# Seven products of block sums in place of eight in 3 of 8 k-pairs of an FFN's gate and up

**Profile.** How to read it: one execution, slowest core, us unless ns; L and a number is a source line. 1 busy time by engine, 2 the same in 40 slices (tenths; PEclk the granted TensorE clock), 3 DMA queues, 4 the chain that set the end, 5 groups by cost and what they waited for, 6 DMA issues and landing times.

```text
span 2476.3 us, 31158 instructions
## 1 busy us (share of the span) xinstructions
PE 2467.1 (100%) x11338; PEld 2051.8 (83%) x11338; DVE 1347.2 (54%) x1604; ACT 1150.2 (46%) x1383; POOL 0.4 (0%) x5
## 2 busy tenths in 40 slices
PE   9999999999999999999999999999999999999999
PEld 7888888888888887888888888888888888888887
DVE  5555555554546665656655545555555555545455
ACT  5444444443435665455454444354444444434343
POOL 0000000000000000000000000000000000000000
PEclk9999999999999999999999999999999999999999
DMA  7666666666666654666644666666666666666665
GB/s 245 188 190 191 186 189 190 189 191 192 188 187 194 180 161 128 194 181 184 188 120 129 194 195 190 190 180 195 186 187 194 187 188 188 192 193 189 192 191 166
DMA packets 186051, 456.97 MB, mean 185 GB/s; under 512 B 14632, under 2 KB 16624, under 8 KB 185968
## 3 DMA queue, kind: packets, MB, share of 16 engines
q1 hardware_dynamic: 185520, 455.52, 62.5%
q10 hardware_dynamic: 448, 0.34, 0.0%
HBM read 453.70 MB, written 2.10 MB: 184 GB/s over the span
## 4 chain that ended last, share of the span: by engine, by line
PE 99%; DVE 0%; DMA 0%; ACT 0%; issue 0%; SPq 0%; ACTq 0%
PE ps L367 45%; PE ps L387 16%; PE ps L389 16%; PE ps L388 16%; PE ps L480 1%; PE ps L397 1%; PE ps L496 1%; PE ps L405 1%; PE ps L507 0%; PE ps L630 0%; DMA raw<-in_w_gate 0%; PE ps L742 0%; DVE wl L1112 0%; ACT wh L761 0%; DVE vd L1217 0%
## 5 line engine op out<-in xcount | busy, mean ns | idle before, releaser
L1112 DVE TENSOR_TENSOR wl<-raw,wh 128x1024 fp32r<-128x1024 f32 x864 | 1056.3, 1225 | 1041.1 <-ACT wh L761 1034.1
L761 ACT ACTIVATE wh<-raw 128x1024 fp32r<-128x1024 f32 x864 | 914.3, 1060 | 1246.4 <-PE ps L389 678.1
L387 PE MATMUL ps<-wh,hT 128*128 128x512 f32 x1664 | 651.8, 392 | 2.5 <-DVE hT L1132 1.8
L389 PE MATMUL ps<-wh,hT 128*128 128x512 f32 x1664 | 648.3, 390 | 0.0
L388 PE MATMUL ps<-wl,hT 128*128 128x512 f32 x1664 | 648.1, 390 | 0.0
L367 PE MATMUL ps<-wh,hT 128*128 128x512 f32 (+1 forms) x1536 | 415.0, 388 | 1.2 <-DVE om L1244 1.0
L387 PEld LDWEIGHTS ps<-wh,hT 128*128 128x128 f32 x1664 | 312.7, 188 | 67.1 <-DVE hT L1132 2.0
L389 PEld LDWEIGHTS ps<-wh,hT 128*128 128x128 f32 x1664 | 312.7, 188 | 65.3
L388 PEld LDWEIGHTS ps<-wl,hT 128*128 128x128 f32 x1664 | 312.9, 188 | 63.6
L367 PEld LDWEIGHTS ps<-wh,hT 128*128 128x128 f32 x1536 | 283.5, 188 | 57.5 <-issue 1.2
L367 PE MATMUL ps<-wl,hT 128*128 128x512 f32 (+1 forms) x768 | 234.5, 387 | 0.0
(11 more groups left out here) (202 smaller groups left out, 1216.8 us busy)
## 6 DMA issues: line engine op xcount, KB each, us to landing
raw<-in_w_in SPq DMA_DIRECT2D x208, 512.0 KB, 3.7
raw<-in_w_gate SPq DMA_DIRECT2D x176, 512.0 KB, 3.7
raw<-in_w_up SPq DMA_DIRECT2D x176, 512.0 KB, 3.7
raw<-in_w_down SPq DMA_DIRECT2D x176, 512.0 KB, 4.4
raw<-in_w_o SPq DMA_DIRECT2D x32, 512.0 KB, 4.2
raw<-in_w_ple_gate SPq DMA_DIRECT2D x32, 512.0 KB, 4.6
raw<-in_w_br_mla SPq DMA_DIRECT2D x16, 512.0 KB, 4.6
raw<-in_w_br_dil SPq DMA_DIRECT2D x16, 512.0 KB, 3.8
```

Of the source, the lines that this page charges most:

```text
L387: pe.matmul(ps[:, b0 + t, :], xh, wh[:, s, c], start=first, stop=False)
L389: mm = pe.matmul(ps[:, b0 + t, :], xl, wh[:, s, c], start=False, stop=last)
L761: act.activation(wh[:, j % SLOTS, :], raw[:, j % SLOTS, :], ACT.Copy).then_inc(hi_ready, 1)
L1112: dve.tensor_tensor(wl[:, j % SLOTS, :], raw[:, j % SLOTS, :], wh[:, j % SLOTS, :].bitcast(F32), ALU.subtract).then_inc(lo_ready, 1)
```

**Old kernel.**

- device time, median of 3: 2476.46 us (2476.12 to 2476.49)
- time of the profiled execution: 2478.16 us
- its span: 2476.3 us
- granted TensorE clock, mean: 0.999
- TensorE matmul, busy: 2467.1 us (100%), 11338 instructions
- TensorE weight load, busy: 2051.8 us (83%)
- VectorE, busy: 1347.2 us (54%)
- ScalarE, busy: 1150.2 us (46%)
- DMA: 456.97 MB, mean 185 GB/s

**Task.**

```python
D_MODEL, SEQ, D_FF = 2048, 256, 5632

def swiglu(h, wg, wu, wd):
    return (jax.nn.silu(h @ wg) * (h @ wu)) @ wd

x = x + 0.5 * swiglu(rmsnorm(x, g_ffn1), w1_gate, w1_up, w1_down)
...          # input projection, two attention branches, merge, output projection
x = x + 0.5 * swiglu(rmsnorm(x, g_ffn2), w2_gate, w2_up, w2_down)
x = x + sigmoid(rmsnorm(x, g_ple) @ w_ple_gate) * (p @ w_ple_proj)
```

**Change tried.** In turns 1 to 9 of each FFN the units of gate and up alternate. For the k-pairs 1, 3 and 5 of such a turn, the token blocks by k-blocks (A) times the k-blocks by (gate, up) (B) is a 2 x 2 by 2 x 2 product of blocks; it is computed with seven products of block sums in place of eight. The sums of A (`FH`, `FL`) are made once for each FFN, in turn 0. The sums of B (`sums`) are made by VectorE from the raw units, rounded by ScalarE into `TH`, and VectorE takes `TL`, each in two halves. Four products go to banks of their own (`b1` to `b1 + 3`) and are added to the others behind the turn (`first_ends`, `turn_ends`). Sigmoid and two multiplications become Silu and one. The turned activations are copied out raw (`aR`); three of their eleven chunks are split in the last turn, eight inside the first half of down. All loops over turns are unrolled.

```diff
+        aR = at("aR", 44 * KB, [P, KF, S])
+        FH, FL = at("FH", 0, [P, 4, 3, P], F32R), at("FL", 6 * KB, [P, 4, 3, P], F32R)
+        sums, ends = at("sums", 12 * KB, [P, 4, BANK]), at("ends", 20 * KB, [P, 4, BANK])
+        TH, TL = at("TH", 28 * KB, [P, 4, BANK], F32R), at("TL", 36 * KB, [P, 4, BANK], F32R)
+        whole_x, forms = at("whole_x", 28 * KB, [P, 3, 2, S]), at("forms", 36 * KB, [P, 4, 3, P])
...
+        FAST_TURNS, FAST_PAIRS = range(1, FFN_TURNS - 1), (1, 3, 5)
+        def fast(n):
+            m, v = divmod(n, FFN_BODY)
+            return n < FFN_TURNS * FFN_BODY and m in FAST_TURNS and v // 2 in FAST_PAIRS
+        def fasts(f, m, index=0):
+            return (f * len(FAST_TURNS) + m - 1) * len(FAST_PAIRS) + index
+        def free_bank(m):
+            return 0 if m % 2 else 4
...
+                        n = m * FFN_BODY + v
+                        p, w = (v // 2, (w_gate, w_up)[v % 2]) if m in FAST_TURNS else (v % 8, (w_gate, w_up)[v // 8])
+                        before = n - SLOTS
+                        square(u0 + n, v, w, 2 * p, m * BANK, 2 if before >= 0 and fast(before) and before % 2 == 0 else 1)
 
...
-                with pe.Fori(1, FFN_TURNS) as i:
-                    pe.wait_ge(gs_ready, PRIMED + f * T * FFN_TURNS + i * T)
-                    for j in range(KD // 2):
-                        if j == 2:
-                            pe.wait_ge(am_ready, PRIMED + f * T * FFN_TURNS + i * T)
-                            pe.wait_ge(a_ready, PRIMED + f * FFN_TURNS + i - 1)
-                            turn_blocks(gs, 6, a_turned)
-                        square_unit(u0 + i * FFN_BODY + j, j, 2 * j, hTh, hTl, 0, KD)
-                    for j in range(KD // 2):
-                        square_unit(u0 + i * FFN_BODY + KD // 2 + j, j, 2 * j, hTh, hTl, 4, KD)
-
-            def down(u0, hi, lo, K, r, ready, before, after, last_turn):
-
-
-                pe.wait_ge(ready, PRIMED + before)
+                for m in range(1, FFN_TURNS):
+                    if m in FAST_TURNS:
+                        fast_turn(u0, f, m)
+                last_of_turns(u0, f)
+            def last_of_turns(u0, f):
+                m = FFN_TURNS - 1
+                pe.wait_ge(a_raw, f * FFN_TURNS + m - 1)
+                pe.wait_ge(g1_free, (f + 1) * len(FAST_TURNS))
+                for j in range(FFN_BODY):
+                    if j == 4:
+                        pe.wait_ge(am_ready, T * (f * FFN_TURNS + m))
+                        pe.wait_ge(ends_ready, 2 * (f + 1) * len(FAST_TURNS))
+                        turn_blocks(gs, 2, a_turned)
+                    square_unit(u0 + m * FFN_BODY + j, j, 2 * (j % 8), hTh, hTl, 6 - 2 * (j // 8), KD)
+            def fast_turn(u0, f, m):
+                u, b0, b1 = u0 + m * FFN_BODY, free_bank(m), free_bank(m + 1)
+                if m == 1:
+                    pe.wait_ge(sig_ready, T * (f * FFN_TURNS + 1))
+                else:
+                    pe.wait_ge(a_raw, f * FFN_TURNS + m - 1)
+                for p in range(KD // 2):
+                    if p == KD // 2 - 1:
+                        pe.wait_ge(am_ready, T * (f * FFN_TURNS + m))
+                        pe.wait_ge(g1_free, f * len(FAST_TURNS) + m)
+                        turn_blocks(gs, b1, a_turned)
+                    if p == FAST_PAIRS[0]:
+                        pe.wait_ge(forms_ready, f + 1)
+                        if m == 1:
+                            pe.wait_ge(ups_out, f + 1)
+                        else:
+                            pe.wait_ge(ends_ready, 2 * (f * len(FAST_TURNS) + m - 1))
+                    if p in FAST_PAIRS:
+                        fast_pair(u + 2 * p, 2 * p, p, FAST_PAIRS.index(p), b0, b1, fasts(f, m, FAST_PAIRS.index(p)))
+                    else:
+                        square_unit(u + 2 * p, 2 * p, 2 * p, hTh, hTl, b0, KD)
+                        square_unit(u + 2 * p + 1, 2 * p + 1, 2 * p, hTh, hTl, b0 + 2, KD)
+            def fast_pair(n, j, p, index, b0, b1, count):
+                s, s1, ka, kb = j % SLOTS, (j + 1) % SLOTS, 2 * p, 2 * p + 1
+                first, last = index == 0, index == len(FAST_PAIRS) - 1
+                def product(bank, x, w, start, stop):
+                    (xh, xl), (yh, yl) = x, w
+                    pe.matmul(ps[:, bank, :], xh, yh, start=start, stop=False)
+                    pe.matmul(ps[:, bank, :], xh, yl, start=False, stop=False)
+                    return pe.matmul(ps[:, bank, :], xl, yh, start=False, stop=stop)
+                def block(k, t):
+                    return hTh[:, k, t * P:(t + 1) * P], hTl[:, k, t * P:(t + 1) * P]
+                def form(a):
+                    return FH[:, a, index, :], FL[:, a, index, :]
+                def weights(slot, c):
+                    return wh[:, slot, c * BANK:(c + 1) * BANK], wl[:, slot, c * BANK:(c + 1) * BANK]
+                def summed(a):
+                    return TH[:, a, :], TL[:, a, :]
+                S1, S3, S2, S4 = (form(a) for a in range(4))
+                T1, T3, T2, T4 = (summed(a) for a in range(4))
+                pe.wait_ge(lo_ready, n + 1)
+                product(b0, block(kb, 0), weights(s, 1), False, False)
+                product(b1, block(ka, 0), weights(s, 0), first, last).then_inc(unit_done, 1)
+                pe.wait_ge(lo_ready, n + 2)
+                product(b0 + 2, S4, weights(s1, 1), False, False).then_inc(unit_done, 1)
+                pe.wait_ge(TL_ready, 2 * count + 1)
+                product(b1 + 2, S3, T3, first, last)
+                product(b1 + 3, S1, T1, first, last)
+                pe.wait_ge(TL_ready, 2 * count + 2)
+                product(b1 + 1, S2, T2, first, last)
+                product(b0 + 1, block(kb, 1), T4, False, False).then_inc(fast_done, 1)
+            def down(u0, hi, lo, K, r, ready, blocks, last_turn):
                 for half in range(2):
                     for k in range(K):
                         if half == 0 and k == 3:
                             last_turn()
-                        if half == 0 and k == K - 4:
-                            pe.wait_ge(ready, PRIMED + after)
+                        if half == 0 and k % 4 == 0:
+                            pe.wait_ge(ready, PRIMED + blocks + k // 4 + 1)
                         if half == 1 and k == 6:
                             pe.wait_ge(res_ready, PRIMED + 4 * (r - 1) + 2)
                             turn(res, LEFT, 0)
                         wide_unit(u0 + half * K + k, k, k, hi, lo, 4 * half, UNIT, K)
 
...
+                for n in range(FFN_TURNS * FFN_BODY):
+                    m, v = divmod(n, FFN_BODY)
+                    target = n + SLOTS
+                    if fast(target) and target % 2:
+                        half_split(u0 + target, target)
+                        sums_high(fasts(f, target // FFN_BODY, FAST_PAIRS.index(target % FFN_BODY // 2)))
+                    else:
+                        ahead(u0 + n, n)
+                    if m == 0:
+                        entry(2 * f, v)
+                        if f == 0 and v == KD // 2 - 2:
+                            act.wait_ge(gains_turned, 2)
+                            act.activation(gcol[:, KD:], ps[:, 7, 0:3 * KD + NG + 2], ACT.Copy).then_inc(gcol_ready, 1)
+                        if v == 12:
+                            act.wait_ge(forms_raw, f + 1)
+                            act.activation(FH[:, :, :, :], forms[:, :, :, :], ACT.Copy).then_inc(forms_hi, 1)
+                    if m in FAST_TURNS:
+                        if v == 2 * FAST_PAIRS[-1] + 1:
+                            act.wait_ge(fast_done, fasts(f, m + 1))
+                            act.activation(ends[:, 0, :], ps[:, free_bank(m + 1), :], ACT.Copy).then_inc(p1_out, 1)
+                        if v == FFN_BODY - 3:
+                            turned_out(f, m - 1, free_bank(m + 1))
+                        if v == FFN_BODY - 1:
+                            act.wait_ge(ends_ready, 2 * (f * len(FAST_TURNS) + m) - 1)
+                            silu(f, m, [ends[:, t, :] for t in range(T)])
+                    else:
...
+                            silu(f, m, [ps[:, 6 + t if m else t, :] for t in range(T)])
+                        if m == 0 and v == FFN_BODY - 1:
+                            act.wait_ge(unit_done, u0 + n + 1)
+                            act.activation(ends[:, 2:4, :], ps[:, 4:6, :], ACT.Copy).then_inc(ups_out, 1)
+                        if m and v == 4:
+                            turned_out(f, m - 1, 2)
+                        if m and v in (5, 8, 11):
+                            chunk_high(f, v // 3 - 1)
+            def half_split(n, j):
+                s = j % SLOTS
+                act.wait_ge(raw_in[s], 16 * (n // SLOTS + 1))
+                act.wait_ge(unit_done, n - (SLOTS - 1))
+                act.activation(wh[:, s, BANK:UNIT], raw[:, s, BANK:UNIT], ACT.Copy).then_inc(hi_ready, 1)
+            def sums_high(count):
```

(184 more changed lines are left out.)

37 lines of the change are left out of this document (16 added, 21 removed).

**After the run.**

| | before | after |
|---|---|---|
| device time, median | 2476.47 us | 2439.50 us |
| span of the profiled execution | 2476.3 us | 2437.9 us |
| matmul instructions | 11338 | 11176 |
| VectorE, busy | 1347.2 us (54%) | 1627.9 us (67%) |
| ScalarE, busy | 1150.2 us (46%) | 1268.9 us (52%) |

The account below looks back on a forecast made before the run. The prediction took TensorE to bound the kernel throughout: 2476.5 us, less 36.7 us for matmuls removed, plus 2 us for small waits, gives 2441.8 us, with a range of 2438.5 to 2453.0 us.

Parts of the forecast that it names:

- The bound: Whole kernel: TensorE bounds it throughout, with the chain of waits 99% PE.
- What goes: Changed pairs on TensorE: 21 matmuls for 24, 162 fewer in all at 0.2267 us each, 36.7 us saved.
- What is added: VectorE in a changed turn: about 38 us of work against about 42.5 us of TensorE; ScalarE stays far below.
- The eight splits of activations: Down projection: the eight splits moved there fit in VectorE's idle 1.5 us per unit.
- 2 us for small waits: TensorE at the closing sums, the first sums and the entries of turns 1 and 10: 2 us added for small waits.
- The tight places: Closing sums about 1 us ahead of the next turn's first changed pair; first sums about 2 us ahead of turned blocks.
- The way to the other side: VectorE's serial round per turn: some 4 us more handovers make TensorE wait about 2 us in 18 turns, ending at 2476 us.

**Why the prediction was right.**

The prediction was 2441.8 us, 2438.5 to 2453.0 us; measured 2439.5 us.

**The bound.** It said that TensorE bounds the kernel throughout. It did and does: the matmul side is busy 100% of the span on both sides, and the chain that ended last is 99% TensorE. The granted clock was 0.999 before and 1.0 after, the 2.4 GHz level.

**What goes.** It counted 162 matmuls fewer at 0.2267 us each, 36.7 us. The main cause of the measured 37.0 us is just this. The instructions fell from 11338 to 11176, a changed turn from 44.41 to 42.37 us, and a changed pair takes 4.76 us for its 21 matmuls. With one product of each changed pair issued twice, and so the count of before, the kernel took 2476.32 us against 2476.28 us of the kernel before, with every other part of the change in place. The Trainium skill, "TensorE: Matmul & The Clock Gate", section "Back-to-back issue gap", puts isolated matmuls of 512 columns at the full clock 518 cycles or about 216 ns apart, and a sustained stream of weight loads and matmuls, which is what runs here, about 131 ns apart. By these two figures of the page the gain would have been estimated at 35.0 or at 21.2 us. The traces show 226.7 ns for these float32r matmuls with a weight load ahead of each, so the measurement decides.

**What is added.** It gave VectorE about 38 us of work in a turn of about 42.5 us and forecast that it would keep ahead. Measured: 88% busy, 37.5 us of 42.37. With the block sums made 8 columns wide, VectorE fell to 61% and the time stayed at 2439.44 us. ScalarE was far below, as forecast (168.71 of 295 us, 57%). The eight splits of activations moved into the down projection fit, as forecast: at the line that its matmuls share with the other wide products TensorE waits 1.2 us in all, for other tiles, as much as before.

**The term that was off: 2 us for small waits.** There were none. TensorE is nowhere held at a changed pair, at the turned blocks or at the entries of turns 1 and 10, and the time without VectorE's sums is the same. Without this term the sum is 2439.8 us. The measured time lay only 1 us above the low end of the range for that reason.

**The tight places.** It named the closing sums (the two additions that complete a turn's gate and up), about 1 us ahead of the next turn's first changed pair, and the first sums (the three that empty the banks of the separate products), about 2 us ahead of the turned blocks. The trace shows 0.72 and 1.36 us: the right places, each margin some 30% narrower than forecast. One step of VectorE is longer than I took it: an operation that waits for the one just before it starts some 0.12 us later. At the closing sums two such waits in the block sums ahead of them come to 0.24 us of the missing 0.28. At the first sums it was something else: with the block sums 8 columns wide they had 1.95 us, so nearly all of the missing 0.64 us comes from splits ahead of them that the full block sums, or the loads behind these, make late.

**The way to the other side.** It said that some 4 us more of handovers in VectorE's serial round (block sums, their rounding, closing sums) would cost TensorE about 2 us a turn, and end at 2476 us. That was a true rival, kept off only by the margins: with one more 1024-wide operation (about 1.14 us) in each changed pair, 3.4 us a turn, the kernel took 2477.6 us, 2.1 us more for each of the 18 turns. Summed over the first FFN's timeline, that is for a turn 0.66 us late at the turned blocks for the first sums, 0.50 at the next turn's first changed pair for the closing sums, 0.50 at the low parts of the block sums, 0.20 at the low part of the half split, and some 0.5 us of slow restarts. So the round that was named is only a part. The largest wait is the one for the first sums, and the chain to it runs through the loads: a changed pair's two slots of `raw` are loaded anew only behind the half split that follows its block sums, the load takes 4.42 us, and ScalarE waits for it. Already in the changed kernel ScalarE waits 40.2 us for loads between 145 and 440 us, where it waited for none before; the prediction does not name this path, and the margins kept it off TensorE. With one such operation a turn, ahead of the closing sums, it took 2450.1 us: 1.14 us of VectorE against a margin of 0.72 us cost 0.63 us a turn (43.00 against 42.37 us), of which 0.10 us is the handover and 0.12 us the slow restart. With the operation in every changed pair VectorE was still idle for 9% of the stretch in which TensorE had to wait for it, so its busy share does not set the limit. For the closing sums, what counts is the stretch from the end of a turn's last unit but one on TensorE, through the split of the unit that takes its slot, the block sums and the closing sums, to the first changed pair of the next turn.

**Left open.** Whether closing sums put ahead of the block sums would widen the margin was not tried, nor a fourth changed pair; by my estimate a fourth would not fit: the rows give VectorE about 6.6 us of starts in a changed pair against 2.3 us in a plain one, so 4.3 us more a turn, and 3.4 us more already took the whole gain.

**What to carry to other kernels.**

Where one engine is busy for all of the span and nothing else holds it, a change is worth the instructions that it takes from that engine, times their start-to-start distance in the trace, and work on the others is free up to a point. That point is not their busy share: find where the bounding engine next needs a result, and read the time between that result's end and the need; here the smallest such margin was 0.72 us, less the 0.10 us of handover, at 67% busy. A busy share of 88% inside the stage, against 67% over the span, was the warning.

**What the runs showed of the hardware.**

A VectorE operation that waits for its own predecessor's result starts later than one that does not. Timeline of VectorE in the changed kernel, the three block sums (the second and the third wait for the one before) and the half split behind them (which does not):

```profile
195.93 1.22 DVE L1352 TENSOR_TENSOR sums<-raw 128x1024 f32<-128x1024 f32 x1
197.18 0.69 DVE L1354 TENSOR_TENSOR sums<-raw,sums 128x512 f32<-128x512 f32 x1
197.91 0.69 DVE L1355 TENSOR_TENSOR sums<-raw,sums 128x512 f32<-128x512 f32 x1
198.52 0.69 DVE L1342 TENSOR_TENSOR wl<-raw,wh 128x512 fp32r<-128x512 f32 x1
```

Start to start, the 512-wide one takes 0.73 us with a dependent behind it and 0.61 us without: 0.12 us for each such wait, on operations of 0.69 us. The Trainium skill, "VectorE: DVE Perf Modes", section "The DRAIN you can't avoid", says that the next operation does not start until the pipe is empty, and that a semaphore after each operation costs nothing extra. The same section adds that a next operation which is not held starts earlier. The rows agree with the first and the last: an operation that waits for its predecessor starts 0.04 us behind its end, one that does not 0.08 us before it. Every operation here raises a semaphore, and by the last row that costs nothing; a wait on the predecessor's own semaphore does cost 0.12 us, so there the measurement decides.

A TensorE that was held restarts slowly. With one more VectorE operation ahead of the closing sums, the first matmul behind the wait lasts 0.47 us in place of 0.39 us, the second starts 0.31 us behind it in place of 0.23 us, and the pair's 21 matmuls take 0.12 us more. With 0.10 us from the end of the sums to the start of the matmul, a wait costs some 0.22 us beyond the bare lateness of its producer. Being held is not needed for it. Timeline of TensorE in the changed kernel, where nothing was held, behind the eight 128-wide matmuls of the turned blocks:

```profile
220.54 0.48 PE L408 MATMUL ps<-wh,hT 128*128 128x512 f32 x1
220.85 0.40 PE L409 MATMUL ps<-wl,hT 128*128 128x512 f32 x1
```

The first 512-wide matmul lasts 0.48 us and the second starts 0.31 us behind it there too. What makes such a start slow is not shown.
